# A mixture-of-experts loop with four expert slots, one halved weight copy and landings signalled ahead of slot waits

**Profile.** The page is one execution under the profiler, slowest core; times in us unless marked ns, Lnnn a source line. Parts: engine busy times, 40 slices in busy tenths (PEclk is TensorE's granted clock), DMA queues, the critical chain, the costliest instruction groups (busy, mean ns, idle before and its releaser), DMA issues.

```text
span 1683.0 us, 21901 instructions
## 1 busy us (share of the span) xinstructions
PE 1437.8 (85%) x8446; PEld 821.9 (49%) x8446; DVE 617.8 (37%) x1202; ACT 520.3 (31%) x774; POOL 303.1 (18%) x291
## 2 busy tenths in 40 slices
PE   6999999878998668889758999898889957878994
PEld 5556567667555323333245565676675533323332
DVE  1251137587114212222234612475761251222234
ACT  2233126432104223343123312363220042333422
POOL 4000029643000100000010000494320001000002
PEclk9999999999999779999979999999999978999997
DMA  8931110316024768882391221104230066888415
GB/s 241 362 82 50 50 54 2 104 54 152 1 75 163 300 266 291 309 309 75 132 368 26 51 71 36 48 1 152 59 73 1 0 251 261 334 316 306 181 51 200
DMA packets 125564, 246.42 MB, mean 146 GB/s; under 512 B 23744, under 2 KB 98040, under 8 KB 112920
## 3 DMA queue, kind: packets, MB, share of 16 engines
q1 hardware_dynamic: 106352, 187.49, 33.0%
q0 software_dynamic: 9088, 29.92, 4.9%
q10 hardware_dynamic: 10024, 27.61, 4.2%
HBM read 217.74 MB, written 27.26 MB: 146 GB/s over the span
## 4 chain that ended last, share of the span: by engine, by line
PE 67%; issue 9%; DVE 8%; ACT 6%; DMA 6%; POOL 3%; SPq 1%; ACTq 1%; DVEq 0%; POOLq 0%
PE ps L1488 22%; PE ps L1908 15%; PE ps L1532 4%; PE ps L1935 3%; ACT scr L636 3%; PE ps L1608 3%; PE ps L1743 3%; POOL scr L569 2%; DMA ring<-in_w_ada_dram 2%; PE ps L1803 2%; ACT hT L636 2%; PE ps L1668 1%; PE ps L1631 1%; DVE hT L1264 1%; PE ps L1766 1%
## 5 line engine op out<-in xcount | busy, mean ns | idle before, releaser
L1908 PE MATMUL ps<-wx,hT 128*64 x576 | 264.9, 614 | 16.9 <-DVE hT L1423 10.0
L1488 PE MATMUL ps<-hT,ring 128*128 128x512 f32 x960 | 263.6, 436 | 8.4 <-ACT hT L636 7.0
L1910 PE MATMUL ps<-wx,hT 128*64 128x512 f32 x576 | 265.0, 614 | 0.0
L636 ACT ACTIVATE wx<-wx 128x4096 f32 x36 | 130.2, 3617 | 256.8 <-SPq L434 228.8
L1488 PEld LDWEIGHTS ps<-hT,ring 128*128 128x128 f32 x960 | 147.2, 192 | 127.3 <-issue 125.7
L1908 PEld LDWEIGHTS ps<-wx,hT 128*64 128x64 f32 x576 | 78.3, 141 | 174.3 <-issue 173.1
L1442 DVE TENSOR_TENSOR i_tok<-ps,i_tok 128x256 f32<-128x256 f32 x36 | 15.3, 425 | 344.6 <-ACT i_tok L636 344.6
L1488 PE MATMUL ps<-pT,ring 128*128 128x512 f32 (+1 forms) x512 | 138.8, 434 | 0.0
L1935 PE MATMUL ps<-wx,i_tok 128*64 x288 | 132.5, 603 | 5.0 <-DVE wx L1432 5.0
L569 POOL TENSOR_SCALAR scr<-scr,st 128x640 f32<-128x640 f32 (+1 forms) x80 | 128.7, 1626 | 43.5 <-DVE st L1137 43.4
L1936 PE MATMUL ps<-wx,i_tok 128*64 128x512 f32 x288 | 132.5, 603 | 0.0
(11 more groups left out here) (246 smaller groups left out, 1989.1 us busy)
## 6 DMA issues: line engine op xcount, KB each, us to landing
ring<-in_w_ada_dram SPq DMA_DIRECT2D x48, 1024.0 KB, 5.5
wx<-in_w_gate_dram SPq DMA_DIRECT2D x32, 1024.0 KB, 4.8
wx<-in_w_up_dram SPq DMA_DIRECT2D x32, 1024.0 KB, 7.7
wx<-in_w_down_dram SPq DMA_DIRECT2D x32, 1024.0 KB, 7.9
y_rows<-scr ACTq DMA_DIRECT2D x36, 512.0 KB, 6.2
ring<-in_w_in_dram SPq DMA_DIRECT2D x14, 1024.0 KB, 10.3
h_rows<-scr ACTq DMA_DIRECT2D x10, 512.0 KB, 2.6
c_dft_s<-const_dft_s_dram SPq DMA_DIRECT2D x2, 2048.0 KB, 14.2
```

Source lines behind the costliest of these rows:

```text
L636: return nc.scalar.activation(out, in_, f, **kw)
L1488: ins = mm(out[:, a:b], lhs, rhs[:, a:b], start=start, stop=stop, **kw)
L1908: mm(bank(2 + j)[0:TS, :].rearrange("p (w n) -> p w n", w=2), xk[:, j, k, 0:TS], w_a[:, :, k, :], start=(k == 0), stop=(k == KC - 1))
L1910: last = mm(bank(2 + j)[TS:P, :].rearrange("p (w n) -> p w n", w=2), xk[:, j, k, TS:P], w_b[:, :, k, :], start=(k == 0), stop=(k == KC - 1))
```

**Starting point.**

| | before |
|---|---|
| time, median of 3 runs | 1690.6 us (1688.22 to 1691.32) |
| profiled execution: its own time, its span | 1685.09 us, 1683.0 us |
| TensorE busy | 1437.8 us, 85% of the span |
| VectorE / ScalarE / GpSimd busy | 617.8 / 520.3 / 303.1 us |
| granted TensorE clock, mean | 0.954 |
| DMA, mean over the span | 146 GB/s, 246.42 MB |

**Task.**

```python
N_GROUPS, EXPERTS_PER_GROUP, MOE_TOP_K, D_EXPERT = 4, 4, 2, 256

def _hier_moe(h, w_gr, b_gr, w_er, b_er, w_gate, w_up, w_down):
    B, L, D = h.shape
    t = h.reshape(B * L, D)
    lg = (jnp.einsum('td,dg->tg', t, w_gr) + b_gr).astype(F32)
    ...
    top_v, top_i = lax.top_k(le_sel, MOE_TOP_K)
    ...
    for g in range(N_GROUPS):
        e0 = g * EXPERTS_PER_GROUP
        e1 = e0 + EXPERTS_PER_GROUP
        a = jnp.einsum('td,edf->tef', t, w_gate[e0:e1])
        u = jnp.einsum('td,edf->tef', t, w_up[e0:e1])
        hid = jax.nn.silu(a) * u * gate[:, g, :, None]
        out = out + jnp.einsum('tef,efd->td', hid, w_down[e0:e1])
    return out.reshape(B, L, D)
```

**Patch.** The ring has four slots instead of three; the second `copy_gu` buffer gives its memory to the fourth slot, and `copy_dn` moves into scratch. The gate and up copy of the next tile is done after the current tile's Silu and input copy, ScalarE copying contraction chunks 0 to 3 and VectorE chunks 4 to 7, and it waits for the product of the current tile, which reads the same buffer; TensorE waits for the second half of the copy only ahead of chunk 4. SyncE loads expert 0 already after the Fourier heads, expert 1 after the output projection, experts 2 and 3 after the token rows are stored, and in the loop signals the landing of an expert ahead of the wait for a slot that comes free. TensorE looks up the next tile's address one tile ahead.

```diff
--- before.py
+++ after.py
@@ -72,7 +72,7 @@
 
 
 XB = 4
-WAYS = 3
+WAYS = 4
 
 
 
@@ -80,8 +80,8 @@
 AT_RING = AT_P + 9600 + 640 + 1280
 AT_DECAYED = AT_RING + RING * 2048
 WX = AT_DECAYED + 2560 + 7680
-EXPERT_AT = (AT_P, AT_RING, AT_DFT)
-COPY_AT = (AT_P + 6144, AT_RING + 6144)
+EXPERT_AT = (AT_DFT, AT_P, AT_RING, AT_RING + 6144)
+COPY_AT = AT_P + 6144
 PLAN_AT = AT_DECAYED + 2048
 
 
@@ -293,8 +293,8 @@
         xg = [scr_flat[:, 2048 + D * b:2048 + D * b + D] for b in range(3)] + [hT_flat[:, 4096:5120]]
         xk = hT_flat[:, 2 * D:4 * D].rearrange("p (b k s) -> p b k s", b=2, k=KC)
         sg, hid, hidT = (i_tok[:, :, :].rearrange("p t e -> p (t e)")[:, DE * b:DE * b + DE] for b in range(3))
-        copy_gu = [wx[:, at:at + 4096] for at in COPY_AT]
-        copy_dn = wx[:, AT_DECAYED:AT_DECAYED + 2048]
+        copy_gu = wx[:, COPY_AT:COPY_AT + 4096].rearrange("p (w k n) -> p w k n", w=2, k=KC)
+        copy_dn = scr_flat[:, 5120:7168]
         yb = scr_flat[:, 0:2048].rearrange("p (b d) -> p b d", b=2)
         hrow = scr_flat[:, 0:2048].rearrange("p (b d) -> p b d", b=2)
         y1 = pT_flat[:, 0:TT * D].rearrange("p (t d) -> p t d", t=TT)
@@ -343,7 +343,7 @@
         tb_in = sem("tb_in"); tb_ps = sem("tb_ps"); tb_ok = sem("tb_ok")
         xg_in = [sem(f"xg_in{i}") for i in range(XB)]; xg_ps = sem("xg_ps"); xk_act = sem("xk_act"); xk_dve = sem("xk_dve")
         gu_in = [sem(f"gu_in{i}") for i in range(WAYS)]; dn_in = [sem(f"dn_in{i}") for i in range(WAYS)]
-        gu_ready = sem("gu_ready"); dn_ready = sem("dn_ready"); gu_cp = sem("gu_cp"); dn_cp = sem("dn_cp")
+        gu_ready = sem("gu_ready"); dn_ready = sem("dn_ready"); gu_act = sem("gu_act"); gu_dve = sem("gu_dve"); dn_cp = sem("dn_cp")
         gu_ps = sem("gu_ps"); gu_s = sem("gu_s"); hid_ok = sem("hid_ok"); ht_ps = sem("ht_ps"); ht_sb = sem("ht_sb"); dn_ps = sem("dn_ps")
         dn_sb = sem("dn_sb"); y_out = [sem(f"y_out{i}") for i in range(2)]
         y_in = [sem(f"y_in{i}") for i in range(TT)]; y_w = sem("y_w"); y_sum = sem("y_sum"); yt_ps = sem("yt_ps"); x_new = sem("x_new")
@@ -442,40 +442,50 @@
 
                 return sp.value_load(last_step[0:1, e:e + 1], min_val=1, max_val=DEPTH * MT)
 
+            def first_expert(l):
+
+                sp.wait_ge(f_o, 2 * (l + 1))
+                load_gate_up(l, 0)
+
             def experts(l):
 
+                if l + 1 == DEPTH:
+                    first_expert(l)
                 sp.wait_ge(op_ps, 2 * OUT_ITEMS * (l + 1))
-                sp.wait_ge(x_mid, 2 * KC * (l + 1))
-                load_gate_up(l, 0)
+                load_gate_up(l, 1)
+                load_down(l, 1)
+                landed_gate_up(l, 0)
+                sp.wait_ge(hr_sb, TT * (l + 1))
+                load_down(l, 0)
+                landed_gate_up(l, 1)
                 if l + 1 < DEPTH:
                     sp.wait_ge(ada_ps, (l + 1) * 2 * ADA_HALF + ADA_EARLY)
-                load_gate_up(l, 1)
-                load_down(l, 0)
-                landed_gate_up(l, 0)
-                sp.wait_ge(hr_sb, TT * (l + 1))
-                load_gate_up(l, 2)
-                load_down(l, 1)
-                landed_gate_up(l, 1)
+                for e in (2, 3):
+                    load_gate_up(l, e)
+                    load_down(l, e)
                 landed_down(l, 0)
-                load_down(l, 2)
                 sp.wait_ge(rt_ok, l + 1)
                 gone = [steps_of(0), None]
                 for e in range(WAYS, NE + 1):
+                    landed_gate_up(l, e - 2)
                     if e < NE:
                         sp.wait_ge(gu_ps, gone[0])
                         load_gate_up(l, e)
-                    landed_gate_up(l, e - 1)
+                    landed_down(l, e - 3)
                     if e > WAYS:
                         sp.wait_ge(dn_ps, gone[1])
                         load_down(l, e - 1)
-                    landed_down(l, e - 2)
-                    gone = [steps_of(e - 2), gone[0]]
+                    gone = [steps_of(e - 3), gone[0]]
+                landed_gate_up(l, NE - 1)
+                landed_down(l, NE - 2)
                 landed_down(l, NE - 1)
 
                 sp.wait_ge(gu_ps, MT * (l + 1))
                 sp.wait_ge(dn_ps, MT * (l + 1))
 
             for n, (kind, l, i) in enumerate(STREAM):
+                if (kind, l, i) == ("ada", 1, 0):
+                    first_expert(0)
                 if (kind, l, i) == ("ada", 1, ADA_EARLY):
                     experts(0)
                 dst, s = next_item(n)
@@ -926,10 +936,11 @@
 
                     at = act.value_load(tile_at[0:1, 2 * i + 1:2 * i + 2], min_val=0, max_val=WX - 6144)
                     no = act.value_load(second_no[0:1, i:i + 1], min_val=1, max_val=DEPTH * NE)
-                    if i >= 2:
-                        act.wait_ge(gu_ps, l * MT + i - 1)
+                    if i >= 1:
+                        act.wait_ge(gu_ps, l * MT + i)
                     act.wait_ge(gu_ready, no)
-                    A_(copy_gu[i % 2], wx[:, bass.ds(at, 4096)], ACT.Copy).then_inc(gu_cp, 1)
+                    w = wx[:, bass.ds(at, 4096)].rearrange("p (w k n) -> p w k n", w=2, k=KC)
+                    A_(copy_gu[:, :, 0:4, :], w[:, :, 0:4, :], ACT.Copy).then_inc(gu_act, 1)
 
                 all_of(act, hr_out, l, TT, 16)
                 act.wait_ge(rt_ok, l + 1)
@@ -938,14 +949,13 @@
                 half_x(0)
                 for i in range(MT):
                     n = l * MT + i
-                    if i + 1 < MT:
-                        copy_gate_up(i + 1)
                     act.wait_ge(gu_ps, n + 1)
                     if i >= 1:
                         act.wait_ge(hid_ok, n)
                     A_(sg, bank(2 + i % 2, DE), ACT.Silu).then_inc(gu_s, 1)
                     if i + 1 < MT:
                         half_x(i + 1)
+                        copy_gate_up(i + 1)
                     act.wait_ge(ht_ps, n + 1)
                     A_(hidT, bank(0, DE), ACT.Copy).then_inc(ht_sb, 1)
                     if i >= 1:
@@ -1422,6 +1432,16 @@
                         dve.wait_ge(gu_ps, l * MT + i - 1)
                     V.tensor_copy(xk[:, i % 2, 4:8, :], bank(1).rearrange("p (k s) -> p k s", k=4)).then_inc(xk_dve, 1)
 
+                def copy_gate_up(i):
+
+                    at = dve.value_load(tile_at[0:1, 2 * i + 1:2 * i + 2], min_val=0, max_val=WX - 6144)
+                    no = dve.value_load(second_no[0:1, i:i + 1], min_val=1, max_val=DEPTH * NE)
+                    if i >= 1:
+                        dve.wait_ge(gu_ps, l * MT + i)
+                    dve.wait_ge(gu_ready, no)
+                    w = wx[:, bass.ds(at, 4096)].rearrange("p (w k n) -> p w k n", w=2, k=KC)
+                    V.tensor_copy(copy_gu[:, :, 4:8, :], w[:, :, 4:8, :]).then_inc(gu_dve, 1)
+
                 def copy_down(i):
 
                     at = dve.value_load(tile_at[0:1, 2 * i + 1:2 * i + 2], min_val=0, max_val=WX - 6144)
@@ -1432,6 +1452,7 @@
                     V.tensor_copy(copy_dn, wx[:, bass.ds(at + 4096, 2048)]).then_inc(dn_cp, 1)
 
                 dve.wait_ge(rt_ok, l + 1)
+                copy_gate_up(0)
                 half_x(0)
                 for i in range(MT + 1):
                     if i < MT:
@@ -1898,16 +1920,17 @@
 
                     n, j = l * MT + i, i % 2
                     w_a = wx[:, bass.ds(at_a, 4096)].rearrange("p (w k n) -> p w k n", w=2, k=KC)
-                    w_b = copy_gu[j].rearrange("p (w k n) -> p w k n", w=2, k=KC)
                     pe.wait_ge(xk_act, n + 1)
                     pe.wait_ge(xk_dve, n + 1)
                     if i >= 2:
                         pe.wait_ge(hid_ok, n - 1)
-                    pe.wait_ge(gu_cp, n + 1)
+                    pe.wait_ge(gu_act, n + 1)
                     for k in range(KC):
+                        if k == 4:
+                            pe.wait_ge(gu_dve, n + 1)
                         mm(bank(2 + j)[0:TS, :].rearrange("p (w n) -> p w n", w=2), xk[:, j, k, 0:TS], w_a[:, :, k, :],
                            start=(k == 0), stop=(k == KC - 1))
-                        last = mm(bank(2 + j)[TS:P, :].rearrange("p (w n) -> p w n", w=2), xk[:, j, k, TS:P], w_b[:, :, k, :],
+                        last = mm(bank(2 + j)[TS:P, :].rearrange("p (w n) -> p w n", w=2), xk[:, j, k, TS:P], copy_gu[:, :, k, :],
                                   start=(k == 0), stop=(k == KC - 1))
                     last.then_inc(gu_ps, 1)
 
@@ -1937,17 +1960,20 @@
                     last.then_inc(dn_ps, 1)
 
                 slots_in(0)
-                at_a, before = None, None
+                def first_half_at(i):
+
+                    return pe.value_load(tile_at[0:1, 2 * i:2 * i + 1], min_val=0, max_val=WX - 6144)
+
+                at = [first_half_at(0)]
                 for i in range(MT):
-                    before = at_a
-                    at_a = pe.value_load(tile_at[0:1, 2 * i:2 * i + 1], min_val=0, max_val=WX - 6144)
```

(7 more changed lines are left out.)

**Predicted.** The prediction took the expert loop, 18 slot tiles a layer, twice, to bound the kernel. Its terms, 39 + 24 + 4 - 8 = 59 us saved, gave 1631 us, between 1614 and 1656.

**Outcome.** The kernel now needs 3.4% less time.

| | before | after |
|---|---|---|
| time, median of 4 runs | 1690.96 us (1688.22 to 1695.14) | 1636.5 us (1633.42 to 1642.17) |
| ratio after to before, 95% interval | | 0.9664 [0.9638, 0.9691] |
| profiled execution: its own time, its span | 1685.09 us, 1683.0 us | 1642.17 us, 1640.1 us |
| TensorE busy, share of the span | 85% | 88% |
| TensorE on the chain that ended last | 67% | 75% |

The account below looks back on a forecast made before the run.

Parts of the forecast that it names:

- Both reasons go: Expert loop: landing signalled after the slot wait, Silu behind the 3.6 us copy; removing both saves 39 and 24 us.
- The copy should just fit: Between two gate and up products: halves of 1.8 us (ScalarE) and 1.2 us (VectorE) fit TensorE's about 5 us other work.
- The strongest way to a slower time: Expert loops: single buffer makes all 36 tiles wait for their copy, 2 us each, about 1760 us; chance of slower 0.03.
- 8 us for tiles that wait for transfers: Expert loops: 8 us taken off the saving, as shorter intervals ask for about an eighth more while experts still arrive.
- 4 us at the start: Start of layer 0: the first gate and up copy, about 3.6 us, leaves it; counted as 4 us saved.
- 39 + 24 - 8 = 55: Expert loops: 17 intervals at 12.06 us save 39 us in layer 0, 24 in layer 1, less 8 for weight waits.

**Why the prediction was right, and where its steps were not.**

The forecast was 1631 us (1614 to 1656) and the kernel took 1636.5 us. The direction, the place of the gain and the total came out; two terms of the sum were wrong, in opposite ways, and one reason was told too broadly. That the total lies so near is thus in part luck.

**The main cause: the Silu no longer waits behind a copy that waits for a late signal.** In the kernel before, one steady interval in the timeline reads (L1894 are the transposes that begin where the gate and up product ends, L423 and L424 the loads of gate and up weights, L1920 the transposes of the hidden values; the last bracket is the idle time and what ended it):

```profile
716.88 1.10 PE L1894 MATMUL ps<-c_ident,scr 128*128 128x128 f32 x8
...
716.99 0.33 SPq L423 DMA_DIRECT2D wx<-in_w_gate_dram  x1
...
717.36 0.43 SPq L424 DMA_DIRECT2D wx<-in_w_up_dram  x1
...
718.03 3.62 ACT L636 ACTIVATE wx<-wx 128x4096 f32 x1 [8.25 <-SPq L434]
...
721.55 0.36 ACT L636 ACTIVATE i_tok<-ps 128x256 f32<-128x256 f32 x1
...
722.55 0.47 PE L1920 MATMUL ps<-c_ident,i_tok 128*128 128x128 f32 x2 [0.98 <-ACT hT L636]
```

The product ends at 716.9 us, SyncE issues two loads into its slot and only then signals a landing; ScalarE, which has been idle for 8.25 us, copies for 3.62 us and does the Silu (721.55) last. TensorE waits 0.98 us ahead of L1920 for what stands behind that copy (the Silu, its product on VectorE and the input copy), and about 0.5 us more passes between L1920 and the next product, which the chain of waits calls issue. So an interval takes 13.66 us instead of 12.06. After the change:

```profile
717.87 1.09 PE L1916 MATMUL ps<-c_ident,scr 128*128 128x128 f32 x8
...
720.23 1.91 ACT L646 ACTIVATE wx<-wx 128x2048 f32 x1 [0.63 <-issue]
...
720.45 1.23 DVE L1443 COPY wx<-wx 128x2048 f32 x1 [0.75 <-issue]
...
722.48 0.51 PE L1943 MATMUL ps<-c_ident,i_tok 128*128 128x128 f32 x2
...
722.91 0.64 PE L1931 MATMUL ps<-wx,hT 128*64 x1
```

The halves of the copy end 4.3 and 3.8 us after the product, at 722.14 and 721.68 us; TensorE comes to L1943, the same transposes, without a wait and starts the next product at 722.91 us, 5.0 us after the last. Seventeen intervals of 13.65 to 13.81 us became 12.06 us, which is 27.7 us.

**"Both reasons go": either alone would have done.** The prediction named two reasons, the signal behind the slot wait and the Silu behind the copy, and treated them as one step. With the signal moved ahead alone in the kernel before, three slots and all, the intervals were 12.06 us and the time 1662.5 us; with the copy halved and put behind the Silu, and nothing else, they were 12.06 us too, at 1654.2 us. The savings of 32 and 40 us add up to more than the 54.5 us of the whole change, since both remove the same 1.6 us an interval. In the changed kernel the signal put back behind the slot wait cost 4.5 us, no more than the runs scatter, and nothing in the steady intervals.

**"The copy should just fit": it did, and only because it was halved.** The estimate of about 5 us of other work on TensorE, 1.8 and 1.2 us for the halves, was close: 5.0, 1.91 and 1.23. With the whole copy on ScalarE, all else as changed, the interval is 13.24 us and the time 1687.6 us, 51 us lost. The strongest way to a slower time that the prediction named, the single buffer making every tile wait 2 us beyond the intervals of before, was therefore real in its mechanism and avoided by 0.8 us, the time from the end of ScalarE's half to the next product; but even with the whole copy the interval stayed below the 13.66 us of the kernel before. The Trainium skill, "VectorE: DVE Perf Modes", section "The TRN2 errata — SBUF-src ops pay a fixed extra latency per instruction", gives a ScalarE copy within SBUF 224 cycles and one for each element at 1.2 GHz, an estimate from that page of 1.89 us for 2048 elements and 3.60 us for 4096; the trace agrees with 1.91 and 3.62 us. By its section "The perf-mode tier table (the rule you actually need)" VectorE's float32 copy of 2048 elements takes 1227 ns; the trace has 1227 ns.

**The term that was too small, and for the wrong reason: 8 us for tiles that wait for transfers.** The loops were to fall from 473.7 us to 34 intervals of 12.06 us, 410 us, plus 8; they came to 427.3, so 17.3 us were lost. The prediction blamed the transfer rate. For 11.7 of them it was SyncE's order again: the change puts the signal of gate and up weights ahead of the wait for a gate and up slot, but the next expert's signal still stands behind the wait for a down slot. In three tiles (two in layer 0, one in layer 1) a copy waited 4.1 us for it while the weights were there. With that signal moved ahead of the down slot's wait as well, those waits are gone, the loops take 415.6 us and the kernel 1628.1 us, while the transfers from 560 to 690 us run at 378 GB/s, faster than the 359 of the changed kernel. The other 5.6 us lie in the first two intervals of each layer. The second ones take 13.83 us with TensorE busy throughout and a granted clock of 0.88, where an interval of 12.06 us has 1.00: these 3.5 us are the clock, for which the forecast had no term. The first ones take 13.21 and 12.93 us, with a granted clock of 0.87 and 0.89 and a wait of 2.15 and 2.18 us for a copy.

**The term that was too small on the other side: 4 us at the start.** It was to be the first copy leaving the start of layer 0. What left was the landing of expert 1, on which that copy waited: 9.2 us on the chain of before, from 553.40 us. A copy stays on the chain, VectorE's half of 1.23 us. From the output projection to the first product it took 122.1 us before and 115.8 us after, 6.3 us less. With experts 0 and 1 loaded late again it was 124.2 us, 8.4 us more than after the change, and the kernel took 1647.4 us. In the nine profiles the four kernels that load them late take 122.1 to 129.5 us there, the five that load them early 115.2 to 120.2 us; the means differ by 8.0 us. At layer 1 nothing was gained (118.9 us before, 119.8 after).

**The fourth slot** helped where tiles wait for landings: with three the changed kernel took 1645.1 us, 8.6 us more, and its steady intervals stayed at 12.06 us.

So the account, from the two profiled executions: 27.7 us from the steady intervals, 18.7 us from the other intervals, most of them tiles that wait for landings (46.4 us of the loops in all, where the forecast had 39 + 24 - 8 = 55), and 6.3 us from the start of layer 0 (where it had 4). The last two are not fully independent: the loads that start early also shorten the loops by 2.6 us. Outside of these the profile after is 7.0 us longer ahead of the output projection of layer 0 and 5.6 us longer between the loops, and 2.8 us shorter behind the last product, which leaves the 42.9 us between the spans. No run explains these other parts, nor the 11.6 us by which the medians differ more than the spans.

**What to carry to other kernels.**

When an engine that merely relays signals stands in order behind other waits, every signal inherits all of them: look in its own waits for what it was doing when a consumer was idle "on" it, and move each signal ahead of each wait that it doesn't need, not only ahead of the nearest one. Two faults in series on one path do not add up: either repair may give the same steady time, so measure each alone before crediting it. A copy into a single buffer cost nothing here, as it fitted into the time between its last reader and its next one; measure that time, and cut the copy over two engines if the whole does not fit.

**What the runs showed that had not been expected.**

After a short wait more time could be lost than the wait itself. In the changed kernel's chain of waits, the product that starts at 597.64 us after a stall, and the one at 626.50 us after none (L1916 starts where the product ends):

```profile
597.64 0.64 PE ps L1931
...
606.42 1.02 PE ps L1916 x8
...
626.50 0.57 PE ps L1931
...
633.52 1.02 PE ps L1916 x8
```

The first of these products as a stretch (engines' busy us, granted clock, DMA share, GB/s):

```profile
597.64:606.35 8.71, 8.71 (x32) 2.71 (x32) 1.38 (x2) 0.03 (x1) 0.00 (x0) 0.80 1.00 393
```

The product at 597.64 us takes 8.8 us and the one at 626.50 us 7.0 us: four of the sixteen matmul pairs of the first ran at half speed. The granted clock was 0.80 over this product and 0.51 from 599.00 to 602.40 us, so nearly all of that stretch ran at 1.2 GHz and not 2.4. TensorE had waited 2.90 us for a copy just before. Of the 4.7 us by which the interval that begins with this product is longer than 12.06, the clock took 1.8; the rest is the wait at its end. It was not so after every wait: the product at 614.37 us, behind a wait of the same length (2.91 us), ran its 7.1 us at full speed (granted clock 1.00). In the run with the signal ahead of the down slot's wait too, the second tile of either layer, behind 2.15 and 2.18 us of waiting, lost 1.7 us in its product in the same way. No run tells why some waits were followed by this and one was not, and that a wait brings the clock down is not shown.

The transfers of the loops also took longer to land. The list of DMA issues of the kernel after (the last number is the median us from issue to landing):

```profile
wx<-in_w_gate_dram SPq DMA_DIRECT2D x32, 1024.0 KB, 6.1
wx<-in_w_up_dram SPq DMA_DIRECT2D x32, 1024.0 KB, 9.4
wx<-in_w_down_dram SPq DMA_DIRECT2D x32, 1024.0 KB, 9.5
y_rows<-scr ACTq DMA_DIRECT2D x36, 512.0 KB, 8.3
```

Before, the same took 4.8, 7.7, 7.9 and 6.2 us, though neither their sizes nor their number changed. The loop is denser now: from 560 to 690 us the transfers moved 359 GB/s, and 298 before. That the density alone did it was not tested, as more loads are also issued back to back. ScalarE's stores slowed along with SyncE's loads: in the changed kernel they took 8.6 us from 585 to 690 us, among the loads of nine experts, and 2.6 us from 730 to 800 us, where no weights are loaded. The Trainium skill, "DMA: Bandwidth & Descriptors", section "Issuing engines are not separate DMA queues", says that transfers issued by SyncE, ScalarE and GpSimd run on the same 16 DMA engines and interleave; the trace agrees with these 8.6 and 2.6 us. With four slots and the signal ahead of both slot waits this latency stayed hidden: in the run with the signal ahead of the down slot's wait too, no copy of gate and up weights waited for a signal from SyncE.
